# Memory queries projected later, the output gated before the state's update, and feed-forward pages rotated: a hybrid decoder layer

## The diff under test

Four things are done, none of which adds or drops work.

First, the memory queries. TensorE's products mq move from behind q to behind ca (and behind "ut" where there is one), just ahead of hgt and, in group 0, of the memory's keys and values. ScalarE's copies move with them, with the wait for the store; behind the first copy stands the last `key_windows`, behind each copy one `ln_silu`, and the other key windows stand behind the later of the tanh of cb. `ln_root` now follows the second v copy (in the sample group the only one). In group 0 the transposes of m1 follow those of m0 directly, and GpSimd loads the mq weights behind ca's.

Second, VectorE gates the convolution's inputs as soon as the fourth decay is done; the LayerNorm's reciprocal (now `ln_recip`) stands behind the first gating, the scaling behind the second, and all windows behind the fourth.

Third, in a tile VectorE normalises the second pair's probabilities and gates the output ahead of the state's update and cast.

Fourth, the feed-forward's pages are rotated by eight, and the wait for the store of h2 moves from product 0 to product 14.

```diff
         def act3(j):
-            return rb(156 * KB + KB * j, 512)
+            return rb(156 * KB + KB * ((j + 8) % 22), 512)
...
@@ TensorE, stage_proj @@
                 if G.gi == 0:
                     norm_T("m0")
-                    pe.wait_ge(*w1_in["mq"].at(3))
                 else:
                     ln_sums(GROUPS[G.gi - 1])
-                for h in range(4):
-                    b = next_bank()
-                    mm(bank(b)[:, 0:Wg], feat("mq", h)).then_inc(*proj_done.up(G.name, "mq", h))
-                    held[b] = mq_ready.at(G.name, h)
                 if G.gi == 0:
                     norm_T("m1")
...
                     held[b] = u_ready.at(G.name, "ut")
+                if G.gi == 0:
+                    pe.wait_ge(*w1_in["mq"].at(3))
+                for h in range(4):
+                    b = next_bank()
+                    mm(bank(b)[:, 0:Wg], feat("mq", h)).then_inc(*proj_done.up(G.name, "mq", h))
+                    held[b] = mq_ready.at(G.name, h)
...
@@ ScalarE, stage_proj @@
-                for h in range(4):
-                    act.wait_ge(*proj_done.at(G.name, "mq", h))
-                    if Pv and h == 0:
-                        act.wait_ge(*br_out[2].at(Pv.gi))
-                    act.copy(qT(G)[:, h, :], next_bank()[:, 0:Wg]).then_inc(*mq_ready.up(G.name, h))
-                    if Pv and h == 1:
+                for tt in range(len(G.tiles)):
+                    act.wait_ge(*proj_done.at(G.name, "v", tt))
+                    act.copy(vb(tt), next_bank()).then_inc(*v_ready.up(G.name, tt))
+                    if Pv and tt == min(1, len(G.tiles) - 1):
                         ln_root(Pv)
                 if G.gi == 0:
                     norm_evac("m1", memT[:, :, 128:256])
-                for tt in range(len(G.tiles)):
-                    act.wait_ge(*proj_done.at(G.name, "v", tt))
-                    act.copy(vb(tt), next_bank()).then_inc(*v_ready.up(G.name, tt))
-                key_windows(0)
-                key_windows(1)
                 for j in range(4):
...
-                    if Pv:
-                        ln_silu(Pv, j)
-                    if j < 2:
-                        key_windows(2 + j)
+                    if j:
+                        key_windows(j - 1)
...
+                for h in range(4):
+                    act.wait_ge(*proj_done.at(G.name, "mq", h))
+                    if Pv and h == 0:
+                        act.wait_ge(*br_out[2].at(Pv.gi))
+                    act.copy(qT(G)[:, h, :], next_bank()[:, 0:Wg]).then_inc(*mq_ready.up(G.name, h))
+                    if h == 0:
+                        key_windows(3)
+                    if Pv:
+                        ln_silu(Pv, h)
...
@@ VectorE, stage_proj @@
                 decay(3)
+                gated(0)
+                if Pv:
+                    ln_recip(Pv)
+                gated(1)
                 if Pv:
                     ln_scale(Pv)
+                gated(2)
+                gated(3)
                 if G.kind == "p":
                     windows_a()
+                    windows_b()
                 else:
                     kends_s()
-                gated(0)
-                gated(1)
-                if G.kind == "p":
-                    windows_b()
-                gated(2)
-                gated(3)
...
@@ VectorE, stage_tiles @@
                         norm_h(nt[tt], gA[:])
+                    probs(2 * tt + 1)
+                    o_gate(G, tt)
                     dve.wait_ge(*kv_done.at(G.name, tt))
...
                     dve.tensor_copy(Sbf[:], S32[:]).then_inc(*S_ready.up(G.name, tt))
-                    probs(2 * tt + 1)
-                    o_gate(G, tt)
                     if tt < 3:
                         maxes(2 * tt + 2)
...
@@ VectorE, feed-forward @@
-                    if j == 0 and G.gi == 0:
+                    if j == 14 and G.gi == 0:
                         dve.wait_ge(*h2_out.at(3))
...
@@ GpSimd @@
-            weights(W("mq"), w1["mq"], w1_in["mq"])
...
             weights(W("ca"), w1["ca"], w1_in["ca"])
+            weights(W("mq"), w1["mq"], w1_in["mq"])
```

More of the change, by code:

```diff
@@ L1311, in ln_center, with ln_recip @@
                     dve.tensor_tensor(LF(G, j), LF(G, j), mean, op=ALU.subtract).then_inc(*own(G.name, "cen", j))
+            def ln_recip(G):
+                dve.wait_ge(*root_ready.at(G.name))
+                dve.reciprocal(ln_var(G), ln_var(G)).then_inc(*own(G.name, "rln"))
             def ln_scale(G):
                 var = ln_var(G)
-                dve.wait_ge(*root_ready.at(G.name))
-                dve.reciprocal(var, var).then_inc(*own(G.name, "rln"))
                 dve.wait_ge(*dve_step.at(G.name, "rln"))
@@ L1481, in stage_sample @@
                 ln_center(G)
+                ln_recip(G)
                 ln_scale(G)
```

## The computation

```python
h = _rmsnorm(x, norm_pre_mix)
z = h @ w_in                       # ca, cb, hq, hf, hi, hgate, mq (512 each) and 3 x 1024 gates
# branch A: u = ca * sigmoid(cb); causal depthwise conv of width 31; LayerNorm; silu; w_conv_out
# branch B: gated linear recurrence, 4 heads with a 128 x 128 state S:
#           S_t = diag(f_t) S_{t-1} + k_t v_t^T ;  o_t = S_t^T q_t ;  rmsnorm(o) * silu(hgate); w_hg_out
# branch C: 4-head cross-attention of the queries mq into 256 memory tokens; w_mem_out
merged = g0 * p_conv + g1 * p_hg + g2 * p_mem          # g = sigmoid of the gates
x = x + _rmsnorm(merged @ w_out, norm_post_mix)
f = (silu(h2 @ w_gate) * (h2 @ w_up)) @ w_down         # h2 = _rmsnorm(x, norm_pre_ffn), width 2816
x = x + _rmsnorm(f, norm_post_ffn)
```

## The kernel as it stood

| | us |
|---|---|
| median of 3 runs (lowest, highest) | 1537.09 (1534.54, 1542.28) |
| the profiled execution | 1537.55 |
| its span on the slowest core, core 3 | 1536.0 |
| spans of the other cores | 1499.9 to 1530.5 |

### Its profile

How to read it: one execution, slowest core, us unless ns; L and a number is a source line. 1 busy time by engine, 2 the same in 40 slices (tenths; PEclk the granted TensorE clock), 3 DMA queues, 4 the chain that set the end, 5 groups by cost and what they waited for, 6 DMA issues and landing times.

```text
span 1536.0 us, 23512 instructions; the slowest of 8 cores (1499.9 to 1536.0 us)
## 1 busy us (share of the span) xinstructions
PE 1282.6 (84%) x8260; PEld 642.7 (42%) x8260; DVE 653.5 (43%) x1017; ACT 513.0 (33%) x1087; POOL 214.9 (14%) x345
## 2 busy tenths in 40 slices
PE   2987787797797554449999899877999999999997
PEld 1444344344344333224444444443444444444445
DVE  5835756756756425124554555441122122212122
ACT  3546357356456335102232333241111101101111
POOL 6323213213223012000010110110000000000000
PEclk9997899898899776669999999999999999999999
DMA  9977927926916978950455522279111021020020
GB/s 210 176 127 116 150 42 115 158 39 111 152 43 86 150 215 279 317 190 1 124 125 139 148 83 72 92 228 359 56 69 42 1 98 40 1 110 28 1 89 29
DMA packets 47519, 176.98 MB, mean 115 GB/s; under 512 B 12251, under 2 KB 13275, under 8 KB 37405
## 3 DMA queue, kind: packets, MB, share of 16 engines
q1 hardware_dynamic: 37037, 128.80, 24.8%
q0 software_dynamic: 10368, 46.67, 22.7%
HBM read 182.86 MB, written 77.20 MB: 169 GB/s over the span
## 4 chain that ended last, share of the span: by engine, by line
PE 63%; DMA 17%; issue 6%; DVE 6%; ACT 4%; POOL 2%; SPq 1%; DVEq 0%; ACTq 0%; POOLq 0%
PE Q L477 49%; PE Q L872 11%; DMA br_d<-arena 9%; DMA h_d<-arena 2%; DMA arena<-w1ca 2%; DMA arena<-gains 2%; DVE S L1467 1%; DMA arena<-b_kt 1%; PE Q L602 1%; DVE stat L1439 1%; DVE arena L1430 1%; DMA x_d<-arena 1%; POOL arena L1647 1%; DVE arena L1451 1%; POOL stat L1622 1%
## 5 line engine op out<-in xcount | busy, mean ns | idle before, releaser
L477 PE MATMUL Q<-arena 128*128 128x512 bf16 (+3 forms) x5096 | 952.8, 348 | 155.4 <-ACT arena L983 40.8
L477 PEld LDWEIGHTS Q<-arena 128*128 128x128 bf16 x5096 | 462.3, 101 | 641.1 <-issue 209.6
L1609 DVE TENSOR_TENSOR arena<-arena,Q 128x512 bf16<-128x512 f32 (+1 forms) x110 | 66.6, 607 | 274.1 <-PE Q L477 263.0
L872 PE MATMUL Q<-arena 128*128 128x512 bf16 x748 | 162.3, 379 | 0.0
L1244 ACT ACTIVATE arena<-Q 128x512 f32<-128x512 f32 (+1 forms) x110 | 58.7, 533 | 293.7 <-PE Q L477 280.9
L1620 POOL TENSOR_SCALAR stat<-stat 128x1 f32<-128x1 f32 x70 | 18.8, 268 | 880.4 <-ACT arena L899 879.4
L1202 ACT ACTIVATE arena<-Q 128x512 f32<-128x512 f32 (+1 forms) x120 | 63.3, 533 | 200.7 <-PE Q L477 180.8
L1562 DVE SCALAR_TENSOR_TENSOR arena<-arena,Q 128x512 f32<-128x512 f32 (+1 forms) x120 | 70.8, 604 | 121.7 <-PE Q L477 64.5
L872 PEld LDWEIGHTS Q<-arena 128*128 128x128 bf16 x748 | 73.2, 98 | 88.0
L899 ACT ACTIVATE arena<-Q 128x1024 bf16<-128x1024 f32 x34 | 34.8, 1024 | 161.4 <-PE Q L872 119.0
L1591 DVE SCALAR_TENSOR_TENSOR arena<-Q,stat,gA 128x1024 f32<-128x1024 f32 x17 | 21.8, 1283 | 111.2 <-POOL stat L1622 111.2
(11 more groups left out here) (167 smaller groups left out, 1091.5 us busy)
## 6 DMA issues: line engine op xcount, KB each, us to landing
b_late<-w_late POOLq DMA_DIRECT2D x27, 1024.0 KB, 14.4
arena<-x_all SPq DMA_DIRECT2D x34, 512.0 KB, 5.1
arena<-b_late SPq DMA_DIRECT2D x10, 1024.0 KB, 15.1
arena<-b_late SPq DMA_DIRECT2D x8, 1152.0 KB, 14.8
x_d<-arena SPq DMA_DIRECT2D x17, 512.0 KB, 6.6
arena<-x_d SPq DMA_DIRECT2D x17, 512.0 KB, 3.2
y<-arena SPq DMA_DIRECT2D x17, 512.0 KB, 2.6
arena<-b_late SPq DMA_DIRECT2D x13, 512.0 KB, 15.1
```

Of the source, the lines that this page charges most:

```text
L477: ins = pe.matmul(out, lhsT=a, rhs=b, start=(start and i == 0), stop=(stop and i == n - 1))
L872: ins = pe.matmul(bank(b), lhsT=act3(j)[:, 128 * tt:128 * tt + 128], rhs=wfd[:, j, 512 * hf:512 * hf + 512], start=(j == 0), stop=(j == 21))
L1609: dve.tensor_tensor(act3(j)[:, 0:G.W], sg3(j % 2)[:, 0:G.W], bank(2 * (j % 2) + 1)[:, 0:G.W], op=ALU.mult).then_inc(*act_ready.up(G.name, j))
```

## Timing with the edit

The kernel now needs 2.9% less time.

| | before | after |
|---|---|---|
| median, first set (us) | 1539.68 (4 runs) | 1498.7 (4 runs), ratio 0.9705 [0.9622, 0.9788] |
| median, second set (us) | 1542.32 | 1494.87, ratio 0.9693 [0.9671, 0.9715] |
| profiled execution (us) | 1537.55 | 1481.11 |
| its span, slowest core (us) | 1536.0, core 3 | 1479.5, core 1 |
| mean of the eight cores' spans (us) | 1520.0 | 1470.6 |

Faster, as forecast. The forecast was 1487, 50 us less; the medians fell by 41 and 47, the profiled execution by 56.

What follows compares the result with a forecast made beforehand. TensorE was taken as held by its matmuls, by query copies waiting for a store, and by waits in the tiles. Terms 29.3 - 7.2 + 0 + 18.2 + 9.9 = 50.2 took 1537.55 to 1487.4, forecast 1487; range about 1468 to 1514.

Steps and rivals of the forecast that it cites:

- Queries behind the convolution: Projections of groups 1 to 3: TensorE's stall for the query copies and its half clock go, 29.3 us gained; ends 0 to 34.
- the store lands at 188.3, 12 us to spare: Group 1's projection: store lands 37.17 us after issue at 151.09, while TensorE first wants a gate bank at 200.5.
- Rival C: Slower: stores land later than now, and the wait is exposed at the gates; at 70 us landing, 1549 us. Chance 7%.
- threshold of 49.4 us: Store landing after issue beyond which TensorE waits; price three times the excess, the whole change slower from 66 us on.
- Group 0: Group 0's projection: nothing covers VectorE's second memory normalisation, 8.6 us idle; cost 7.2 us, ends 5.4 and 9.
- Tiles: Output gated ahead of the state's update: 1.4 us a tile for 13 tiles, 18.2 us gained; ends -4 to 26.
- the transposes' wait for the probabilities: Sign in the tile stages: the probabilities' transposes, waiting 33.1 us before, should wait under 18 us in all.
- Rotated pages: Feed-forward's start: TensorE's 8.12 us idle behind h2's store and 1.73 of half clock go, 9.9 us; ends 7 and 10.
- ScalarE's copy for the same store: Feed-forward's start: ScalarE's copy of the sample's hidden states, waiting on h2's store, is late next but covered by 0.7 us.
- Sample group: Sample group's projection: nothing counted, since the convolution still waits for its prefix; ends a loss of 3, gain of 5.5.
- Rival B: Tile stages don't shorten, since maxima, score mask and update end last instead of the gating: 1505 us. Chance 14%.
- Rival D: No change: lost tile and projection gains, with group 0's lost cover, eat the gains: 1535 us. Chance 6%.

Runs made afterwards that it cites:

- the experiment on its order: Changed kernel with VectorE's old order behind the fourth decay (reciprocal, scaling and first windows ahead of the convolution inputs' gating): 1519.91 us, ratio 0.9863 [0.984, 0.9885].
- the gating alone: Kernel before with only the output gated ahead of the state's update and cast in each tile: ratio 0.9957 [0.9918, 0.9997], 6.6 us.
- second profiled execution: Changed kernel run once more, nothing altered, against the kernel before: median 1494.87 us, ratio 0.9693 [0.9671, 0.9715]; in the profiled execution slowest core 5 with 1493.0.
- the two kernels without the query move: Kernel before with only the output gated ahead of the state's update (ratio 0.9957), and with only the feed-forward's pages rotated (1537.0 us, ratio 0.9943).
- the cover: Changed kernel with group 0's v products put between the memory's transposes: 1486.63 us, ratio 0.9623; once more 1480.11 us, ratio 0.9632, both to the kernel before.

## Review

### Why the prediction came right, and where its steps were off

- **Queries behind the convolution, 29.3 forecast.** Measured 25.5 and 19.7 on the mean of the cores, 32.4 on core 3, on which the sum was made. The mechanism is the forecast one: no break in the projection, and VectorE's gating in time (the experiment on its order shows what else would have come). The step that failed is "the store lands at 188.3, 12 us to spare". I carried the landing of 37.17 over unchanged. It became 38 to 53 (longest landing of a core). Shorter tiles alone make it later (49.4 instead of 36.4 on core 0 with the gating alone), and each conversion taken away brings it forward by some 10 us, so the conversions set it. What the shorter tiles change is how far these have come: on core 1 two are unfinished at the store's issue before and after alike, issued 21 and 17 us ahead of it before, 18 and 15 after; they land 4 and 16 us behind its issue before, 7 and 21 after. And TensorE arrives earlier, at 168.49 - 148.68 = 19.8 us into the group instead of 22.1, as the half clock ahead of it went too. The cover is some 46.6 us from the issue, not 49.4. Where the store came later than that, a part was lost again, up to 17.6 us on a core in the second profiled execution.
- **Rival C** therefore was no 7% case apart from the forecast but a part of it. Its direction and place were right, its threshold of 49.4 us nearly (46.6), and the prediction even says that a shorter tile stage leaves more casts unfinished; its chance and its form were wrong: it takes a share in both traced executions, 3.6 us of idle at most in the first and 7.1 in the second, well short of the 66 us that would turn the sign. Group 3 has no part in it, against the price's three groups: the store that it waits for lands after 31 to 37 us.
- **Group 0, 7.2 of cost.** Measured 8.2; idle 8.39 against 8.6. The mechanism is right. The size may agree in part by luck: the two kernels without the query move show +2.6 and +3.3 in this stretch, and the cover takes away 4.9, so some 3 of the 8.2 may belong to the execution of before and not to the move.
- **Tiles, 13 x 1.4 = 18.2.** Measured 24.4 for the twelve of groups 0 to 2, so 2.0 each, and +0.8 in group 3, where I had 1.4 of gain. The order of events was right: the transposes' wait for the probabilities fell to 13.0 (under 18 forecast). What the count left out is in part the clock. Granted clock of the tiles of groups 0, 1 and 2 before, and of group 0's after, core 3:

```profile
101.00:150.00 49.00, 36.94 (x503) 22.52 (x502) 31.25 (x85) 33.79 (x103) 16.57 (x25) 0.84 0.63 95
218.00:266.00 48.00, 33.07 (x498) 19.61 (x496) 30.73 (x83) 33.80 (x102) 16.57 (x26) 0.96 0.57 90
337.00:385.00 48.00, 34.56 (x492) 20.88 (x492) 30.52 (x81) 33.62 (x102) 16.96 (x26) 0.89 0.54 91
```
```profile
106.00:148.00 42.00, 32.16 (x500) 19.58 (x500) 29.53 (x82) 33.93 (x103) 16.11 (x26) 1.00 0.61 107
```

  With the gating alone it is 1.00 as well, and groups 1 and 2 after have 1.00 too. TensorE in group 1 before, from the same tiles as the earlier trace rows:

```profile
232.73 1.27 PE L602 MATMUL Q<-arena 64*64 64x512 bf16 x20
...
241.98 0.38 PE L649 MATMUL Q<-identb,arena 128*128 128x128 bf16 x4 [2.36 <-DVE arena L1451]
...
244.82 2.28 PE L602 MATMUL Q<-arena 64*64 64x512 bf16 x20
```

  The same 20 convolution matmuls took 1.27 us in one tile and 2.28 in the next, behind an idle of 2.36. But group 1's tiles, at 0.96 before, gained 7.9 us on this core, those of groups 0 and 2, at 0.84 and 0.89, 9.2 and 9.1: an estimate from these is 0.3 us a tile that go with the clock, half of the missing 0.6 (2.0 less 1.4). The order itself was worth more than 1.4: the transposes' waits alone fell by 33.1 - 13.0 = 20.1 us, 1.7 for each of the twelve tiles. This split is argued from the rows, not tested.
- **Rotated pages, 9.9.** Core 3, the core it was read on, gave 10.6; core 1 only 3.9, the mean 6.1, and alone 8.8 us of the slowest core's time (interval 4 to 13). Right in kind; the term holds for the core that waited longest. ScalarE's copy for the same store did not take its place: 0.67 us is the largest idle in the first products.
- **Sample group, nothing** (ends -3 to +5.5): -0.8 and +1.8 of length. Right.
- **Rival B** falls: the tiles shrank. Its signs are there in small, on core 3: the exponentials wait 13.9 us for the maxima (7.4 before), the state's matmuls 4.7 for the mask (1.1 before), at most 1.2. **Rival D** falls with the time.
- The sum, 50.2, is near the measured 41 to 56 with two errors of opposite sign in it: tiles 5 us better, projections 4 to 10 us worse. That the sum came so near is in part luck.

### What to carry to other kernels

A wait for a transfer that is moved behind other work must be costed with the transfer's new landing, not the old one: ask how many bytes are in the queues when it is issued, and whether the change shortens the stretch in which they drain. Where a speed-up of one stage is followed by a longer stall on a DMA, as with the gating alone (24 us gained, 21 given back), move one transfer out of the crowd and measure; here, moving several moved the stall. Sum a term over all the cores before trusting it, since the slowest core of before need not be the slowest after.

### What the runs showed of the hardware that was not expected

- Cores of a neighbouring pair (0 and 1, 2 and 3, and so on) differ: in the profiled execution after, one core of each lands its longest store after 38 to 40 us and the other after 47 to 49, with the same program. In the second traced execution no such halves are seen (44.7 to 52.9). With one conversion less beside the store all cores' longest landings lie within 30 to 33. What decides between the two cores was not tried.
- A stretch whose DMA share reads 0.48 (mixing) or 0.61 (tiles) was not free for more conversions: five more in the mixing stage cost 33 us, seven issued ahead of and early in the tiles 6 to 7 us a group.
- With gaps of 2 us shortened in stages of short instructions, the granted clock of whole tile stages on core 3 went from 0.84, 0.96 and 0.89 to 1.00.
